# Attention outputs kept with features on partitions and projected by group, with scores three rounds ahead of transposes

## The chip, the cores and the metric

The kernel runs on one core of one Trainium2 chip. The metric is the time of one execution on the device in microseconds (us).

## What is computed

Two layers, each an attention mixer with four head groups and a mixture of experts, on x of 512 tokens by 1024 features in float32:

```python
for l in range(DEPTH):
    h = rms_norm(x, attn_norm[l])
    x = x + mixer(h, ...)
    h = rms_norm(x, ffn_norm[l])
    x = x + hier_moe(h, ...)

# in mixer: four groups of 4 heads, 64 features each
o_a = stick_breaking_attention(...)             # group A
o_b = banded_attention(...)                     # group B, window 128, sinks
o_c = gates0 * compressed + gates1 * selected + gates2 * window   # group C
o_d = mla_attention(...)                        # group D, rotary part
o = jnp.stack([o_a, o_b, o_c, o_d], axis=2)     # (B, S, 4, 256)
o = rms_norm(o, out_norm.reshape(4, 256)).reshape(B, S, 1024)
return o @ w_out
```

Each group's 256 features have a root mean square of their own per token. It is a factor per token and group, so it may be put on before or after the product with that group's 256 rows of w_out, as long as the groups' products are summed after it.

## The kernel before

A program for each engine is written out by hand; engines wait for each other through counted semaphores, and each runs its own list in order. All data of a layer stays in SBUF, in x (tokens on partitions, four tiles of 128) and in a large buffer named arena by the profile, which holds the projections, the heads, the outputs and later a ring of six slots for expert weights.

A layer goes: projections of the normed x in seven chunks of columns (TensorE L586), up-projections for group D, attention, output projection (L780), routing, and 32 experts (L810 to L830) whose weights SP loads through the ring (L465). SP also issues the next layer's small parameters (L454, a list of 26 transfers) when the routing is done, ahead of the load for expert 6; the list of the first layer stands ahead of the second chunk of w_in at the start of the program.

Attention is 46 rounds. A round U is a kind, a pair of heads and a tile of 128 queries: 0 to 7 stick-breaking (A), 8 to 15 sliding window (B), 16 and 17 the compressed branch of group C (cmp), 18 to 25 its selected branch (slc), 26 to 37 its window branch (win), with four rounds (lat) that turn the heads of group D between, and 38 to 45 group D. A round is as wide as the keys its queries see, 128 to 512 columns (at most 256 in B). Over U from -2, each engine does its part of several rounds in one iteration:

- TensorE: scores(U+2) (L688, compressed L671), turn(U), which transposes the probabilities (L706, compressed L703), turn_back of the pair of heads that ended at U-2 (L731), values(U-1) (L721, compressed L716). Values give outputs with features on partitions, two heads of 64 in one PSUM bank for 512 tokens. turn_back transposes them into tokens on partitions.
- DVE: logits(U+2), which adds bias and takes the row's maximum (L1264; compressed L1241 to L1244), stick(U+1), a scan and a subtraction (L1275, L1276), and head_out(U-2), which makes the factor 1/sum, for group C times the gate (L1296 to L1301), on a tile of 128 x 8, and multiplies the turned outputs into xoc (L1307, or L1304 and L1305 where a branch is added).
- ACT (all through the helper line L889): the copy of the outputs from PSUM into oT ahead of turn_back, the exponentials of round U+1 into prb (four buffers, two rounds of two sides), the sigmoids of U+2, and the copies of the transposed probabilities of U.
- POOL: powers for the norms (L1506), and in the middle of attention the norm and the rotation of group D's queries and keys, twice one product after another: L1538 and L1539 over 128 x 1536, six smaller ones L1542 to L1547.

ACT sums squares of the outputs group by group. The roots of groups A, B and C (L1552) and their product with the outputs (L1555, one POOL instruction over 128 x 3072) run at the end of attention, while TensorE does its last rounds. After the last turn_back, head_out of group D, four squares, a mean (L1110), a power, DVE's scale L1348 and 32 transposes L558 follow; eight evictions apply out_norm (g_out) and give hT. Then L780 multiplies: for each token tile and half of D eight matmuls accumulate over all 1024 features in one of three PSUM banks, and DVE adds the bank to x (L1359). As tiles finish, they are transposed (L577) and give router logits (L774).

w_out is one transfer of 4 MB over all 128 partitions, issued when the values of round 37 are done; the loads for experts 0 and 1 follow it on SP. That of expert 4 waits for the last turn_back, those of 2 and 3 for the end of L780.

In the profile a matmul shows as two records and a transpose as one, so that "x16" of L721 are eight matmuls and "x8" of L706 eight transposes.

## Time and profile before

| | us |
|---|---|
| median of 3 runs | 1405.04 |
| range of the runs | 1404.22 to 1405.08 |
| the profiled execution, its own time | 1404.35 |
| its span | 1402.4 |
| TensorE busy | 1182.6 (84%) |
| DVE busy | 442.1 (32%) |
| ACT busy | 315.5 (22%) |
| POOL busy | 244.3 (17%) |

The profile is one execution. Matmuls are pipelined, so the sum of their durations is larger than the time from start to start, and a busy TensorE need not be at its peak. Line numbers are those of the kernel before. In layer 1 the attention's scores begin at 207.75 and its last values end at 330.03; layer 2 shows the same pattern from 893.45 on.

### The profile page before, as it was taken

How to read it: one execution, taken by the hardware profiler on the slowest of the kernel's cores; microseconds unless marked ns; L12 is line 12 of the kernel's file. 1: busy time of each engine (PE TensorE's matmuls, PEld its weight loads, DVE VectorE, ACT ScalarE, POOL GpSimd, SP SyncE). 2: the span in 40 equal slices, each digit the busy share in tenths (PEclk: the TensorE clock that was granted, in tenths of full speed). 3: DMA queues.
4: the chain of work that ended last, by engine and by line, in shares of the span. 5: the costliest groups of instructions: out<-in, count | busy, mean ns of one | idle time of the engine just before them, and what ended most of it. 6: DMA issues, size and time to landing. Idle time of an engine off the chain costs nothing.

```text
span 1402.4 us, 17522 instructions
## 1 busy us (share of the span) xinstructions
PE 1182.6 (84%) x6878; PEld 702.4 (50%) x6878; DVE 442.1 (32%) x1019; ACT 315.5 (22%) x923; POOL 244.3 (17%) x219
## 2 busy tenths in 40 slices
PE   4999998796985998788879999788969589987783
PEld 2555565464454554444445566455645455544441
DVE  1111228664124221111230211677531422211123
ACT  2111136574120000000020111466811200000000
POOL 0110000702001222221110110043010033222210
PEclk9999999898996999999979999989989689999997
DMA  6321400018037999999752151000540769999995
GB/s 206 113 90 45 103 1 1 1 36 355 15 134 236 374 379 394 392 386 387 309 205 90 54 124 15 0 1 1 216 174 31 299 245 387 387 385 392 391 375 197
DMA packets 84319, 278.12 MB, mean 198 GB/s; under 512 B 20095, under 2 KB 42623, under 8 KB 66572
## 3 DMA queue, kind: packets, MB, share of 16 engines
q1 hardware_dynamic: 71628, 251.21, 48.2%
q0 software_dynamic: 11456, 21.58, 4.7%
q10 hardware_dynamic: 1152, 4.19, 0.7%
q8 instruction: 56, 0.92, 0.3%
q14 instruction: 27, 0.22, 0.0%
HBM read 271.12 MB, written 23.11 MB: 210 GB/s over the span
## 4 chain that ended last, share of the span: by engine, by line
PE 64%; DMA 18%; DVE 6%; SPq 6%; issue 3%; ACT 2%; POOL 1%; POOLq 0%; DVEq 0%; ACTq 0%
PE ps L586 21%; DMA arena<-in_moe_w_up 15%; PE ps L818 10%; PE ps L780 8%; SPq L465 5%; PE ps L688 4%; PE ps L830 3%; PE ps L721 3%; PE ps L706 3%; PE ps L810 3%; PE ps L558 2%; DMA arena<-expert_out 1%; DVE arena L1275 1%; PE ps L774 1%; SPq L454 1%
## 5 line engine op out<-in xcount | busy, mean ns | idle before, releaser
L818 PE MATMUL ps<-arena,hT 128*64 128x256 f32 x2048 | 270.1, 397 | 57.5 <-DMA arena<-in_moe_w_up 55.7
L586 PE MATMUL ps<-arena,hT 128*128 128x384 f32 (+1 forms) x896 | 295.7, 491 | 4.9 <-ACT hT L889 4.6
L586 PEld LDWEIGHTS ps<-arena,hT 128*128 128x128 f32 x896 | 171.8, 193 | 120.3 <-issue 10.7
L818 PEld LDWEIGHTS ps<-arena,hT 128*64 128x64 f32 x2048 | 136.3, 140 | 164.3 <-DMA arena<-in_moe_w_up 86.2
L889 ACT ACTIVATE sq<-ps 128x128 f32<-128x128 f32 x128 | 35.6, 278 | 503.1 <-PE ps L824 279.2
L1566 POOL DMA_INDIRECT expert_out<-sq,to_row x64 | 65.0, 1016 | 362.2 <-DVE sq L1467 320.2
L1456 DVE TENSOR_TENSOR hT<-ps,g_ffn 128x512 f32<-128x512 f32 x66 | 45.6, 692 | 258.5 <-PE ps L810 258.5
L830 PE MATMUL ps<-arena,sq 128*64 128x512 f32 x512 | 120.8, 592 | 0.9 <-ACT sq L889 0.9
L780 PE MATMUL ps<-arena,hT 128*128 128x512 f32 x256 | 112.3, 594 | 1.8 <-ACT hT L889 1.8
L889 ACT ACTIVATE arena<-ps 128x512 f32<-128x512 f32 (+4 forms) x234 | 92.8, 446 | 78.0 <-PE ps L706 20.8
L1506 POOL TENSOR_TENSOR rs<-ss,neghalf 128x8 f32<-128x8 f32 (+4 forms) x14 | 36.9, 2637 | 338.7 <-DVE ss L1110 338.7
L688 PE MATMUL ps<-arena 64*128 64x256 f32 (+7 forms) x320 | 74.0, 485 | 10.3 <-DVE hT L1244 6.7
L780 PEld LDWEIGHTS ps<-arena,hT 128*128 128x128 f32 x256 | 47.7, 190 | 57.6 <-issue 55.5
L706 PE MATMUL ps<-con,hT 128*128 128x128 f32 x376 | 62.7, 294 | 13.8 <-DVE hT L1276 12.4
L889 ACT ACTIVATE hT<-hT,mrow 128x256 f32<-128x256 f32 (+3 forms) x128 | 67.9, 536 | 11.6 <-DVE mrow L1264 11.4
L1467 DVE COPY sq<-ps 128x512 f32<-128x512 f32 x64 | 44.2, 691 | 77.0 <-PE ps L830 77.0
L706 PEld LDWEIGHTS ps<-con,hT 128*128 128x128 f32 x376 | 42.7, 146 | 46.2 <-DVE hT L1276 22.0
L810 PE MATMUL ps<-con,hT 64*128 64x64 f32 x400 | 54.8, 280 | 9.9 <-DMA hT<-expert_in,of_token 9.9
L810 PEld LDWEIGHTS ps<-con,hT 64*128 64x128 f32 x400 | 47.8, 200 | 30.1 <-issue 19.9
L1561 POOL DMA_INDIRECT hT<-expert_in,of_token x50 | 48.2, 965 | 73.5 <-DVE of_token L1441 47.4
L830 PEld LDWEIGHTS ps<-arena,sq 128*64 128x64 f32 x512 | 36.8, 137 | 46.6 <-issue 37.7
L889 ACT ACTIVATE arena<-ps,rsx 128x384 f32<-128x384 f32 (+3 forms) x40 | 17.8, 481 | 183.5 <-PE ps L586 183.5
(213 smaller groups left out, 1097.2 us busy)
## 6 DMA issues: line engine op xcount, KB each, us to landing
arena<-in_moe_w_gate SPq DMA_DIRECT2D x64, 1024.0 KB, 21.8
arena<-in_moe_w_up SPq DMA_DIRECT2D x64, 1024.0 KB, 26.2
arena<-in_moe_w_down SPq DMA_DIRECT2D x64, 1024.0 KB, 25.4
arena<-in_w_in SPq DMA_DIRECT2D x12, 1536.0 KB, 7.3
arena<-in_w_out SPq DMA_DIRECT2D x2, 4096.0 KB, 13.3
arena<-expert_out SPq DMA_DIRECT2D x8, 1024.0 KB, 8.1
arena<-in_nsa_cmp_w SPq DMA_DIRECT2D x4, 1024.0 KB, 14.8
expert_in<-arena ACTq DMA_DIRECT2D x8, 512.0 KB, 2.9
```

What stands on the lines that cost most here:

```text
L465: sp.dma_start(dst, src).then_inc(s_[s], 16)
L586: ins = mm(ps[:, t, 0:n], hTc[:, k, t * P:(t + 1) * P], win[c % 2][:, k, 0:n], start=k == 0, stop=k == KC - 1)
L688: after(mm(ps[:, banks[side], 0:n], q_of(kind, p, i, side), k_of(kind, p, i, n, side), start=True, stop=True), "scores")
L706: ins = nc.tensor.transpose(ps[:, 4 + side, c0:c0 + P], prb[(2 * U + side) % 4][:, c0:c0 + P], ident)
L780: ins = mm(ps[:, j % 3, :], hTc[:, k, j // 2 * P:(j // 2 + 1) * P], w_o[:, k, j % 2 * 512:(j % 2 + 1) * 512], start=k == 0, stop=k == KC - 1)
L810: ins = nc.tensor.transpose(ps[:, 4 + s % 2, k * S:(k + 1) * S], xe[s % 4][:, k::KC], con[0:S, C_ID:C_ID + S])
L818: ins = mm(ps[c * S:(c + 1) * S, 2 + s % 2, 0:FH].rearrange("p (g f) -> p g f", g=2), xeT[s % 2][:, k, :], ring_gu[s % NRING][:, :, k, c * ...
L830: ins = mm(ps[hf * S:(hf + 1) * S, (0, 6)[s % 2], :], aT[:, s % 2, c, :], ring_d[s % NRING][:, c, hf * 512:(hf + 1) * 512], start=c == 0, ...
L889: return nc.scalar.activation(out_, in_, f, **kw)
L1456: return V.tensor_tensor(xeT[s], ps[:, 4 + s, :].rearrange("p (k s) -> p k s", k=KC), bc(g_ffn[:, :].unsqueeze(2), [P, KC, S]), ALU.mult)
L1561: pool.indirect_dma_start(xe[e % 4], None, xn_rows, bass.IndirectOffsetOnAxis(ap=of_token[0:S, e:e + 1], axis=0), bounds_check=T - 1, oob_ ...
L1566: pool.indirect_dma_start(y_rows, bass.IndirectOffsetOnAxis(ap=to_row[:, e:e + 1], axis=0), ye[e % 4], None, bounds_check=4 * T - 1, oob_i ...
```

## The change

Outputs of attention are never turned back. A buffer oc holds them as 8 chunks of 128 features by 512 tokens. For group A, ACT copies the values out of PSUM with the gain g_out as scale and squares them for the sum. For the other groups, DVE makes the factors (factors, one iteration after the pair's last round), TensorE spreads them over 64 partitions a head (spread: 8 matmuls with the broadcast factor column as weights and the identity as the other operand, into bank 7), and DVE multiplies oT with that bank (apply). ACT squares the result one iteration later, and POOL applies the gain per chunk (gain_of, tensor_scalar 128 x 512). The sums of squares over the 256 features are TensorE matmuls with one column (group_sums). DVE makes the mean (group_mean) and POOL the power (root_of_group).

The output projection has 32 units (tile, half, group) of two matmuls. Groups are no longer summed in PSUM: DVE's scalar_tensor_tensor scales each unit by the group's root and adds it to x. Units 0 and 1 are placed ahead of the last values.

Scores and logits run three rounds ahead (U+3), exponentials and sticks two (U+2). w_out is loaded by group and by half of the partitions, in 8 transfers, since features now lie on partitions in another order. out_norm comes as 4 small transfers into rows of cpos, and is transposed with it. Below, after the diff's core, are two places in the order of instructions.

```diff
-                (g_out[:, :], of("out_norm").rearrange("o (p k) -> p (o k)", k=KC)),
+                *[(cpos[CMP_L + 2 * g:CMP_L + 2 * g + 2, :].rearrange("p (s c) -> p s c", s=2),
+                   of("out_norm").rearrange("o (g p s c) -> g (o p) s c" if g in (0, 3) else "o (g s p c) -> g (o p) s c", g=4, p=2, s=2)[g])
+                  for g in range(4)],
...
+        SUMS_AT = {R_GRP_A + 3: 0, R_GRP_B + 5: 1, R_GRP_C + 4: 2}
...
                 sp.wait_ge(s_["pv"], at("pv", upto(has_values, R_GRP_C, 1)))
-                load(w_o, a["w_out"][bass.ds(l, 1)].rearrange("o (p k) n -> p (o k) n", k=KC), "wout_in")
+                for g in range(4):
+                    for side, r in enumerate(HALVES):
+                        load(w_o[r, 2 * g:2 * g + 2, :], by_chunk(a["w_out"][bass.ds(l, 1)], g, side), "wout_in")
...
-                sp.wait_ge(s_["oT_mm"], at("oT_mm", pairs_upto(NRD - 1)))
+                sp.wait_ge(s_["head_out"], at("head_out", OUTS))
                 gate_up(4)
                 down(4)
...
-                def turn_back(pp):
-
-                    pe.wait_ge(s_["oT_rdy"], at("oT_rdy", pp + 1))
...
+                def spread(U):
+
+                    q = out_no(U)
+                    pe.wait_ge(s_["fac_rdy"], at("fac_rdy", q + 1))
+                    if q:
+                        pe.wait_ge(s_["head_out"], at("head_out", q))
...
+                    for t in range(NT):
+                        for side in range(2):
+                            c = 2 * t + side
+                            ins = mm(ps[HALVES[side], 7, t * P:(t + 1) * P], den2[:, c:c + 1].broadcast_to([P, HD]), ident, start=True, stop=True)
+                    after(ins, "oT_mm")
+
+                def group_sums(g):
...
-                for U in range(-2, NRD + 3):
...
+                for U in range(-3, NRD + 3):
                     if ends_pair(U - 2):
                         pp = pair_no(U - 2)
                         act.wait_ge(s_["pv"], at("pv", upto(has_values, U - 2, 1)))
-                        if pp >= 2:
-                            act.wait_ge(s_["oT_mm"], at("oT_mm", pp - 1))
-                        after(A(oT[pp % 2], ps[:, 6, :], ACT.Identity), "oT_rdy")
-                    if has_exp(U + 1):
-                        probs(U + 1)
-                    if is_stick(U + 2):
-                        stay(U + 2)
+                        if rounds[U - 2][0] == "A":
+                            k = chunk_of(U - 2)
+                            A(oc[:, k, :], ps[:, 6, :], ACT.Identity, scale=g_out[:, k:k + 1])
+                            square(k, ps[:, 6, :])
...
+                        else:
+                            q = out_no(U - 2)
+                            if q >= 2:
+                                act.wait_ge(s_["head_out"], at("head_out", q - 1))
+                            after(A(oT[q % 2], ps[:, 6, :], ACT.Identity), "oT_rdy")
+                    if 0 <= U - 3 and squared_late(U - 3):
+                        act.wait_ge(s_["head_out"], at("head_out", out_no(U - 3) + 1))
+                        square(chunk_of(U - 3), oc[:, chunk_of(U - 3), :])
+                    if has_exp(U + 2):
+                        probs(U + 2)
+                    if is_stick(U + 3):
+                        stay(U + 3)
                     if 0 <= U < NRD:
                         copy_probs(U)
...
+                def apply(U):
+
+                    kind = rounds[U][0]
+                    q, dst = out_no(U), oc[:, chunk_of(U), :]
+                    dve.wait_ge(s_["oT_rdy"], at("oT_rdy", q + 3))
+                    dve.wait_ge(s_["oT_mm"], at("oT_mm", q + 1))
                     if kind in ("slc", "win"):
-                        link(V.tensor_tensor(otmp, src, f, ALU.mult))
+                        link(V.tensor_tensor(otmp, oT[q % 2], ps[:, 7, :], ALU.mult))
                         after(V.tensor_tensor(dst, dst, otmp, ALU.add), "head_out")
                     else:
-                        after(V.tensor_tensor(dst, src, f, ALU.mult), "head_out")
-                    dve.wait_ge(s_["head_out"], at("head_out", pp + 1))
-                for U in range(-2, NRD + 3):
-                    if plain(U + 2):
-                        logits(U + 2)
-                    if is_stick(U + 1):
-                        stick(U + 1)
-                    if ends_pair(U - 2):
-                        head_out(U - 2)
+                        after(V.tensor_tensor(dst, oT[q % 2], ps[:, 7, :], ALU.mult), "head_out")
+                    dve.wait_ge(s_["head_out"], at("head_out", q + 1))
...
+                for U in range(-3, NRD + 3):
+                    if plain(U + 3):
+                        logits(U + 3)
+                    if is_stick(U + 2):
+                        stick(U + 2)
+                    if 0 <= U - 2 and scaled_out(U - 2):
+                        apply(U - 2)
+                    if 0 <= U - 1 and scaled_out(U - 1):
+                        factors(U - 1)
+                    if U - 1 in SUMS_AT:
+                        group_mean(SUMS_AT[U - 1])
...
+                for n, (t, h, g) in enumerate(units):
+                    dve.wait_ge(s_["rs_rdy"], at("rs_rdy", R_GRP[g]))
+                    dve.wait_ge(s_["wo_mm"], at("wo_mm", n + 1))
...
+                    after(V.scalar_tensor_tensor(xs, ps[:, n % 3, :], rs[:, 32 + 4 * t + g:33 + 4 * t + g], xs, ALU.mult, ALU.add), "wo_ev")
...
-                pool.wait_ge(s_["ms_rdy"], at("ms_rdy", R_G))
-                after(G.tensor_tensor(by_group(rs), by_group(ss), by_group(neghalf), ALU.pow), "rs_rdy")
-                pool.wait_ge(s_["rs_rdy"], at("rs_rdy", R_G))
-                og = xo[:, :].rearrange("p (t g c) -> p t g c", t=NT, g=4)[:, :, 0:3, :]
-                after(G.tensor_tensor(og, og, by_group(rs).unsqueeze(3).broadcast_to([P, NT, 3, 256]), ALU.mult), "og_rdy")
-                rsqrt(R_O, rs[:, 35:48:4], ss[:, 35:48:4], P, NT)
+                pool.wait_ge(s_["ev_act"], at("ev_act", G_POS[0] + 1))
+                for g in range(1, 4):
+                    gain_of(2 * g)
+                    gain_of(2 * g + 1)
+                    root_of_group(g)
```

TensorE at the end of attention, from the turn of round 43 on, before. L731 is turn_back, L558 are the transposes into hT, L780 is the output projection.

```order
L706 MATMUL ps<-con,hT 128x128 x4
L731 MATMUL ps<-con,arena 128x128 x4
L721 MATMUL ps<-arena,sq 64x128 x2
L706 MATMUL ps<-con,hT 128x128 x6
L721 MATMUL ps<-arena,sq 64x128 x4
L706 MATMUL ps<-con,hT 128x128 x8
L721 MATMUL ps<-arena,sq 64x128 x14
L731 MATMUL ps<-con,arena 128x128 x4
L558 MATMUL ps<-con,arena 128x128 x32
L780 MATMUL ps<-arena,hT 128x512 x24
```

The same place after. L743 is turn, L758 is values, L772 is spread, L799 are the projection's matmuls by unit and L784 is a group's sums of squares.

```order
L743 MATMUL ps<-con,hT 128x128 x4
L772 MATMUL ps<-con,den 64x128 x8
L758 MATMUL ps<-arena,sq 64x128 x2
L743 MATMUL ps<-con,hT 128x128 x6
L758 MATMUL ps<-arena,sq 64x128 x4
L743 MATMUL ps<-con,hT 128x128 x8
L758 MATMUL ps<-arena,sq 64x128 x6
L799 MATMUL ps<-arena 128x512 x4
L758 MATMUL ps<-arena,sq 64x128 x8
L772 MATMUL ps<-con,den 64x128 x8
L799 MATMUL ps<-arena 128x512 x10
L784 MATMUL ps<-ones,sq 128x1 x8
L799 MATMUL ps<-arena 128x512 x18
```

The 32 transposes are gone, four matmuls of the projection stand ahead of the last values, and one spread stands between those values and the other units, with the last group's sums behind five of them.

TensorE in the middle, at the turn of the compressed round and the start of the selected branch, with its waits, before. L703 and L716 are the compressed branch's turn and values, L731 is turn_back, and head_out, oT_rdy and cmpT_ev are given by DVE and ACT.

```order
L703 MATMUL ps<-con,sq 128x128 [waits probs_sm,probT_ev]
L703 MATMUL ps<-con,sq 128x128 x3
L721 MATMUL ps<-arena 64x128 [waits probT_ev]
L721 MATMUL ps<-arena 64x128 x3
L688 MATMUL ps<-arena 128x256 [waits logits]
L688 MATMUL ps<-arena 128x256
L731 MATMUL ps<-con,arena 128x128 [waits cmpT_ev,head_out,oT_rdy]
L731 MATMUL ps<-con,arena 128x128 x3
L716 MATMUL ps<-arena,vblk 128x512 [waits probT_ev,oT_rdy]
L688 MATMUL ps<-arena 128x384 [waits logits]
L688 MATMUL ps<-arena 128x384
L706 MATMUL ps<-con,hT 128x128 [waits probT_ev,probs_sm] x2
```

After, from the same turn on (now L740), where scores are L725, values of the compressed branch L753 and spread L772. fac_rdy is given by DVE's factors.

```order
L740 MATMUL ps<-con,sq 128x128 [waits probs_sm,probT_ev]
L740 MATMUL ps<-con,sq 128x128 x3
L758 MATMUL ps<-arena 64x128 [waits probT_ev]
L758 MATMUL ps<-arena 64x128 x3
L725 MATMUL ps<-arena 128x384 [waits logits]
L725 MATMUL ps<-arena 128x384
L772 MATMUL ps<-con,den 64x128 [waits head_out,fac_rdy]
L772 MATMUL ps<-con,den 64x128 x7
L753 MATMUL ps<-arena,vblk 128x512 [waits probT_ev,oT_rdy]
L725 MATMUL ps<-arena 128x512 [waits logits]
L725 MATMUL ps<-arena 128x512
L743 MATMUL ps<-con,hT 128x128 [waits probT_ev,probs_sm] x2
```

The scores ahead of the turn back of the second window pair are those of a round later, and where four transposes waited for the last outputs (oT_rdy) and for the use of the ones before, eight matmuls now wait for the factors and for that use.

## Rows read from the trace of the kernel before

**Rows 1.** The page, the chain that ended last, by line.
```profile
PE ps L586 21%; DMA arena<-in_moe_w_up 15%; PE ps L818 10%; PE ps L780 8%; SPq L465 5%; PE ps L688 4%; PE ps L830 3%; PE ps L721 3%; PE ps L706 3%; PE ps L810 3%; PE ps L558 2%; DMA arena<-expert_out 1%; DVE arena L1275 1%; PE ps L774 1%; SPq L454 1%
```

**Rows 2.** Stretches of layer 1: length, busy (instructions) by engine, clock, DMA share.
```profile
core 0: us, PE busy (x) PEld busy (x) DVE busy (x) ACT busy (x) POOL busy (x), PEclk, DMA share, GB/s
...
220.00:236.00 16.00, 13.36 (x99) 8.26 (x97) 13.48 (x28) 9.05 (x22) 0.00 (x0) 0.80 0.00 1
...
249.20:271.40 22.20, 14.52 (x80) 8.31 (x78) 17.38 (x36) 10.14 (x34) 21.65 (x15) 0.76 0.00 1
271.40:303.80 32.40, 32.01 (x275) 22.04 (x273) 20.91 (x69) 24.32 (x81) 1.82 (x3) 0.96 0.01 2
...
348.20:409.60 61.40, 61.40 (x187) 30.78 (x187) 6.81 (x14) 9.98 (x21) 1.67 (x3) 1.00 0.06 26
```

**Rows 3.** Timeline at attention's end: start, us, engine, line, operation, idle before.
```profile
328.13 1.90 PE L721 MATMUL ps<-arena,sq 128*64 128x128 f32 x28
...
330.48 5.32 POOL L1555 TENSOR_TENSOR arena<-arena,rs 128x3072 f32<-128x3072 f32 x1
...
330.73 0.66 PE L731 MATMUL ps<-con,arena 128*128 128x128 f32 x4 [0.70 <-ACT arena L889]
...
331.42 4.40 DVE L1297 TENSOR_SCALAR den<-den 128x8 f32<-128x8 f32 x1 [3.38 <-PE ps L731]
...
336.09 0.69 DVE L1307 TENSOR_TENSOR arena<-ps,den 128x512 f32<-128x512 f32 x1
...
338.88 1.02 POOL L1506 TENSOR_TENSOR rs<-ss,neghalf 128x4 f32<-128x4 f32 x1 [3.08 <-DVE ss L1110]
339.93 1.23 DVE L1348 TENSOR_TENSOR arena<-arena,rs 128x1024 f32<-128x1024 f32 x1 [1.13 <-POOL rs L1506]
...
341.26 6.00 PE L558 MATMUL ps<-con,arena 128*128 128x128 f32 x32 [9.87 <-issue]
...
348.15 1.10 PE L780 MATMUL ps<-arena,hT 128*128 128x512 f32 x2 [0.89 <-ACT hT L889]
```

**Rows 4.** Timeline, TensorE's widest scores, transposes and values, and router logits.
```profile
293.27 1.13 PE L688 MATMUL ps<-arena 64*128 64x512 f32 x4 [0.29 <-DVE mrow L1264]
...
297.24 1.09 PE L706 MATMUL ps<-con,hT 128*128 128x128 f32 x8
...
299.07 1.09 PE L721 MATMUL ps<-arena 128*64 128x128 f32 x16
...
409.39 1.87 PE L774 MATMUL ps<-w_rt,hT 128*128 128x36 f32 x16
```

**Rows 5.** Timeline of the middle of attention, TensorE and DVE.
```profile
255.00 0.80 PE L688 MATMUL ps<-arena 64*128 64x128 f32 x4 [3.36 <-DVE hT L1244]
...
265.74 3.22 DVE L1301 TENSOR_TENSOR den<-den,gates 128x8 f32<-128x8 f32 x1
...
269.78 1.09 PE L731 MATMUL ps<-con,arena 128*128 128x128 f32 x4 [4.32 <-issue]
```

**Rows 6.** Waits from 207 to 272: in total, times, longest.
```profile
PE ps L706 <- DVE hT L1276: 6.1, 7, 2.0
```

**Rows 7.** ACT's groups in attention of layer 1: busy us, mean ns, idle.
```profile
L889 ACT ACTIVATE arena<-ps 128x512 f32<-128x512 f32 x33 | 18.8, 596 | 11.5 <-PE ps L721 5.4 <-PE ps L706 3.0 <-PE ps L716 2.0
...
L889 ACT ACTIVATE hT<-hT,mrow 128x512 f32<-128x512 f32 x12 | 8.5, 717 | 4.8 <-DVE mrow L1264 4.8
```

**Rows 8.** The page, DMA issues: count, KB each, us to landing.
```profile
arena<-in_w_out SPq DMA_DIRECT2D x2, 4096.0 KB, 13.3
```

**Rows 9.** Two stretches: compression weights, and expert weights (columns as rows 2).
```profile
149.00:152.00 3.00, 3.00 (x11) 1.78 (x10) 0.62 (x1) 0.00 (x0) 0.00 (x0) 1.00 1.18 181
...
640.00:688.00 48.00, 40.47 (x275) 21.09 (x273) 9.96 (x18) 3.06 (x11) 8.77 (x9) 0.96 1.02 395
```

**Rows 10.** SP's queue in layer 1.
```profile
311.51 0.33 SPq L465 DMA_DIRECT2D arena<-in_w_out  x1
...
436.44 0.43 SPq L454 DMA_DIRECT2D g_out<-in_out_norm  x1
```

251 lines of the change are left out of this document (137 added, 114 removed).

## Prediction

> **What bounds the kernel now.** The first view is the chain of work that ended last, by line. [rows 1] It says that the end is set by TensorE (the projections at L586, the experts at L818, the output projection at L780, attention at L688, L706 and L721) and, late in each layer, by the stream of expert weights. So an edit in attention or ahead of the output projection counts when it changes what TensorE does or waits for. The experts come after routing, which comes after the output projection, so a saving there moves the rest of the layer forward whole: of the expert weights only the first slots can be loaded ahead, and the others wait for slots that the same work frees.
>
> The second view is the table by stretch of layer 1. [rows 2] From 220 to 236 TensorE is busy for 13.36 of 16 us, from 249.2 to 271.4 for 14.52 of 22.2 us at a granted clock of 0.76; from 271.4 to 303.8 and in the output projection it has no gap. Two stretches of attention have air in them, and the rest pays in full for each matmul added.
>
> The third view is the timeline of attention's end. [rows 3] Attention's last values end at 328.13 + 1.90 = 330.03, and the first L780 starts at 348.15: 18.1 us in which TensorE does four transposes (L731) and 32 (L558), 6.66 us, and waits 11.4. Here a chain over four engines ends last: copy, transposes back, DVE's factors L1297 (4.40 us for 8 columns, because POOL's L1555 runs until 335.80), the multiply L1307, ACT's squares, the mean, POOL's power, the scale L1348, the 32 transposes, and their evictions. Layer 2 repeats the pattern.
>
> **The change part by part**, per layer first.
>
> *The end of attention.* The output projection is cut into 32 units of two matmuls of 512 columns, one unit for a token tile, a half of D and a head group. It multiplies outputs that were never turned back, and the group's root is put on by DVE at eviction. So the 18.1 us go. What stands between the last values and the units now is the last spread (8 matmuls). It waits for factors(45), which needs only the exponentials' sums and is queued on DVE an iteration early, so I give it no wait. A spread has the form of the widest values (16 records from SBUF, 64 columns of weights): 1.09. [rows 4] The squares' sum of the last group, 8 matmuls of one column, also goes onto TensorE: 16 records like those of L774 at 1.87. [rows 4] I take the L774 row, since there too the weight loads of 128 columns set the pace. Units 0 and 1 run ahead of the last values; they are only moved. The end of attention is thus 1.1 + 1.9 - 18.1 = **-15.1 us**.
>
> What hides the rest of the last group's chain (spread, multiply 0.69, square, gain on POOL, sums, root 1.02) is units 2 to 11, which need only groups 0 to 2. A unit is at most 1/32 of the 61.4 us stretch [rows 2], 1.92 us, and without the transposes and logits in that stretch about 1.7; ten of them are 17 us against a chain of some 7 us, so this cover holds. DVE's eviction of a unit, 0.69 for 512 columns as in L1307 [rows 3], is under the 1.7 us of a unit, and with three banks it hides; there are 32 of them now instead of 8, and 32 x 0.69 = 22 us fit under 55. If the root of group 3 were late, DVE would stop at the first unit of group 3 and TensorE three units behind that.
>
> *Attention's own TensorE work.* Ten spreads of 1.09 take the place of twelve turns back of 0.66 at most (the four last of these I have counted above, so eleven here and nine spreads): 9.8 - 7.3 = +2.5. Three sums of squares at 1.87 are +5.6. [rows 3, 4] Where TensorE has no gap, all this is on the path: **+8.1**.
>
> *The lead.* Scores to exponentials go three rounds ahead of the transposes instead of two. In the stick-breaking rounds transposes wait for DVE's subtraction L1276, 6.1 us in 7 waits. [rows 6] DVE itself is nearly full there (13.48 of 16 us [rows 2]), so a longer lead can only take away what comes from the start and from lumps; the two head copies of group A (0.69 each, like L1307) leave DVE too. The bounds are 0 and -6.1; I take **-2.5**, two fifths, because DVE's load stays.
>
> *The middle.* Between 249.2 and 271.4 TensorE waits 3.36 us at 255.00 for the logits of the compressed round, and 4.32 us at 269.78 for head_out, whose L1301 takes 3.22 us for 8 columns. [rows 5] Both are DVE's small operations held up while POOL does the rope's wide products. With the change the compressed scores come one round sooner against the rope's start, and a turn back no longer waits for the whole of head_out. But factors(U), with the same L1297 and L1301 forms, still sit in that stretch and every spread waits for them, and apply waits behind them on DVE. The ends are all of 7.7 us gone and one blocked operation more (3.22 here, 4.40 at the end [rows 3, 5]); I take **-1.5**. I take so little because POOL's chain is as long as before and two of the spreads fall into it.
>
> *Removed from the side engines.* Twelve squares of 256 columns on ACT, L1555 on POOL (5.32) and the power L1552 go; six gains of 512 columns on POOL come. None is on the path before the tail, since ACT is not full (two widest exponentials and two copies are 1.43 + 1.19 = 2.6 us [rows 7]). Nothing counted.
>
> *DMA issues.* out_norm arrives in 4 small transfers instead of one, 3 more in a row on SP, each 0.43 and 0.04 to the next. [rows 10] They stand in the list of parameters ahead of the router's weights, for which the program's first work waits, and ahead of the load of expert 6, behind which the stream runs at a share of 1.02 of the DMA engines. [rows 9] So each list costs 3 x 0.47 = 1.4 in full: **+2.8** in the program. w_out now comes as 8 transfers of 512 KB on 64 partitions each, 7 more issues (3.3 us) ahead of the experts' loads. Before, it was issued at 311.51 [rows 10] and landed 13.3 us later [rows 8]; first use was at 348.15, 36.6 us after. Now the first use is unit 0, ahead of the last values: 328.13 - 311.51 = 16.6, plus the added spreads and the third sum (about 2.5), so 19 us after issue. At the rate of before it is there in time. I count nothing, and take the other end as a rival.
>
> **The sum.** Per layer -15.1 + 8.1 - 2.5 - 1.5 = -11.0; two layers -22.0; with the lists -19.2. I add 2 us in all for new short waits in the rounds that have no gap now, since ACT's exponential of round U+2 now shares its buffer with the probabilities that turn(U) reads; the bound for these is in the rivals. That makes -17.2. The profiled execution itself took 1404.35 us, so 1387.2 for one like it; the median of the runs is 0.7 above that, so **1388**.
>
> **The rivals.**
>
> *w_out arrives late.* For it: the expert weights, on all partitions, move at 395 GB/s, while the compression weights, on 64 partitions, move at 181 GB/s with the engines' share at 1.18. [rows 9] Against it: those are rows of 512 bytes, which alone can explain the rate, and here both halves are in the queue at once. At 181 GB/s the 4.19 MB take 23.2 us and, were it a tenth better, 21; against 19 us the first unit waits 2 to 5 us for it and the clock may fall once in that wait, 1 to 2 more. Two layers: +4 to +14, so 1392 to 1402.
> The Trainium skill (SBUF - State Buffer, section "Door 1: The DMA port swizzle") says that a transfer onto 64 partitions of one half reaches 8 of SBUF's 16 ports, which speaks against this change; by it, this rival's time would hold unless the two halves overlap. The 181 GB/s of the row agrees in size, without telling the ports from the short rows.
>
> *The locks move into the spreads.* DVE's factors for the second window pair and the compressed pairs fall into the rope's products, each one held some 3 us as L1301 is now, while a spread and behind it values and scores wait. For it: factors have both of the forms that were blocked. Against it: a spread comes one iteration after its factors. If two blocks per layer fall on the path where I took one of the old waits as partly gone, the middle is +1.5 to +3.5 instead of -1.5: 1394 to 1398.
> The Trainium skill (same page, section "Who interferes with whom") says that DVE and GpSimd share one port pair as an exclusive lock, and that an operation of DVE with one SBUF input and one from PSUM stays out of it; by that the multiply in apply is free and the factors and the addition are not. The 3.22 and 4.40 us of blocked 8-column operations agree with it.
>
> *The air goes entirely.* If both waits in the middle go and the stick phase runs ahead, the layer gains 7.7 + 4 instead of 4.0: about -7 more in each layer less what DVE still needs, 1373 to 1380.
>
> *The exponentials become the bound, and the kernel is slower.* exp(U+2) waits for turn(U), then copy(U) stands behind it on ACT, and turn(U+1) waits for that copy. For the widest rounds ACT needs two exponentials and a copy between two turns, 1.43 + 0.60 = 2.0 us [rows 7], and handing over; TensorE has half of a turn, values and scores in between, 0.55 + 1.09 + 1.13 = 2.8 us [rows 4]. So it is hidden by some 0.6 us. In the rounds that end a pair ACT has a copy and a square more (1.2), but TensorE has a spread more (1.09). It begins to cost once hand-overs and mixed widths eat more than that; the sign turns when 32 softmax rounds cost 17.2/64 = 0.27 us each on the path in both layers. If they cost 0.4 each, with the clock falling at the added gaps, the time is 1388 + 26 = 1414. Against it is the slack above.
>
> *The change doesn't do what it says.* The order of the instructions shows that it does: the last group's factors and the 32 transposes are gone and units stand in front of the last values. I give it nothing.
>
> **The numbers.** Forecast, with its neighbours from the bounds of the lead and the middle (1381 to 1393): 0.50. w_out late: 0.18. Locks in the spreads: 0.12. The air goes entirely: 0.12. Exponentials as the bound: 0.08, of which half ends above 1407.8. Within 0.2% (which is what a measurement of this kernel can tell from no change) are the lower part of that rival and the top of the late load. The range that holds 8 in 10 is 1376 to 1401. Faster by over 0.2%: 0.91. Within: 0.04. Slower: 0.05.
>
> **What the next profile would show.** Step by step: from the last values to the first unit behind them some 1.1 us, no transposes at L558; ten spreads of about 1.1 and four groups of sums of about 1.9; TensorE's wait for L1276 down from 6.1 to near 3.5; the last values some 4 us later in the layer than the 330.03 of before, less what the start list adds; the expert stream 1.4 us later against its fetch. I am wrong if unit 0 waits for w_out, if a spread waits for DVE more than a microsecond in more than one place, if turns wait for exponentials in the rounds from 271 on, or if sums of one column cost more than 2 us.

## The result and the profile after

| | median | range | 
|---|---|---|
| before | 1405.06 | 1404.19 to 1408.4 (6 runs) |
| changed | 1413.14 | 1408.32 to 1417.46 (6 runs) |

The ratio is 1.0054 (95% interval 1.0035 to 1.0074): the changed kernel is slower by half a per cent, where 1388 was forecast. Its own runs spread over 9 us, twice as wide as before. The profiled execution is the slowest of the six (1417.46, span 1415.7); I use it for where things stand, and medians for what they cost.

The page's chain of the changed kernel, which answers to [rows 1], and its row on w_out, which answers to [rows 8]:

```profile
PE ps L623 21%; DMA arena<-in_moe_w_up 15%; PE ps L882 9%; PE ps L799 8%; SPq L499 6%; PE ps L725 3%; PE ps L743 3%; PE ps L758 3%; PE ps L894 3%; PE ps L874 2%; DVE arena L1340 1%; ACT hT L953 1%; DMA arena<-expert_out 1%; ACT arena L953 1%; PE ps L772 1%
...
arena<-in_w_out SPq DMA_DIRECT2D x16, 512.0 KB, 12.5
```

TensorE has the same places. New is L953, ACT's helper line, which the chain of before did not show, and of which the transposes and values wait. The waits of TensorE, from the first scores to the end of the first units in layer 1 (in total, times, longest), against [rows 5, 6]:

```profile
PE ps L743 <- ACT arena L953: 9.2, 10, 1.5
PE ps L799 <- issue: 4.3, 1, 4.3
PE ps L772 <- DVE den L1362: 3.4, 2, 3.1
PE ps L758 <- ACT arena L953: 2.4, 2, 1.7
PE ps L772 <- DVE den L1358: 1.5, 1, 1.5
...
PE ps L743 <- DVE hT L1341: 0.2, 1, 0.2
```

The wait for the stick, 6.1 us before [rows 6], is 0.2. In its place stand 11.6 us for ACT's copies (L743 and L758), 4.9 us for DVE's factors at the spreads and 4.3 us at the first unit, L799. In layer 2 the copies cost 14.9 us and the first unit 3.0.

The end of attention, timeline of TensorE, against [rows 3]. L784 is a group's sums:

```profile
341.85 0.88 PE L758 MATMUL ps<-arena,sq 128*64 128x128 f32 x12
347.02 6.33 PE L799 MATMUL ps<-arena 128*128 128x512 f32 x8 [4.29 <-issue]
353.28 1.09 PE L758 MATMUL ps<-arena,sq 128*64 128x128 f32 x16
354.20 1.04 PE L772 MATMUL ps<-con,den 128*64 128x128 f32 x16
355.18 8.91 PE L799 MATMUL ps<-arena 128*128 128x512 f32 x20
363.93 1.84 PE L784 MATMUL ps<-ones,sq 128*128 128x1 f32 x16
```

The last values end at 354.37, and the next unit begins at 355.18, 0.8 us later; 18.1 us were there before [rows 3]. So the tail is gone as forecast. The last values come 24.3 us later than 330.03, though: 4.3 are the wait at unit 0, 6.3 the two units themselves (the same eight records take 3.7 in e5 below, at full clock), and 13.9 is attention's growth, where I had 4.1; the first scores come 0.2 earlier.

I call *attention's length* from here on the time from the first scores to the end of the last values in layer 1's profile, without the wait at unit 0 and without the first two units: 122.3 us before, 354.37 - 207.54 - 4.29 - 6.33 = 136.2 in the changed kernel.

### The profile page after: what moved, and what is told of

The parts are those of the page before. It is cut to its first block, busy times and chain, and to the rows that moved or that the text cites. A ratio compares the mean times of both kernels' runs of the same rounds, so it can differ in the third digit from the quotient of the medians.

```text
span 1415.7 us, 18286 instructions
## 1 busy us (share of the span) xinstructions
PE 1207.0 (85%) x7166; PEld 718.4 (51%) x7166; DVE 454.9 (32%) x1057; ACT 306.7 (22%) x867; POOL 251.4 (18%) x233
## 3 DMA queue, kind: packets, MB, share of 16 engines
q10 hardware_dynamic: 1152, 4.19, 0.7%
## 4 chain that ended last, share of the span: by engine, by line
PE 61%; DMA 17%; SPq 8%; DVE 7%; ACT 3%; issue 3%; ACTq 0%; POOLq 0%; DVEq 0%
PE ps L623 21%; DMA arena<-in_moe_w_up 15%; PE ps L882 9%; PE ps L799 8%; SPq L499 6%; PE ps L725 3%; PE ps L743 3%; PE ps L758 3%; PE ps L894 3%; PE ps L874 2%; DVE arena L1340 1%; ACT hT L953 1%; DMA arena<-expert_out 1%; ACT arena L953 1%; PE ps L772 1%
## 5 line engine op out<-in xcount | busy, mean ns | idle before, releaser
L882 PE MATMUL ps<-arena,hT 128*64 128x256 f32 x2048 | 275.1, 403 | 54.3 <-DMA arena<-in_moe_w_up 52.4
L623 PEld LDWEIGHTS ps<-arena,hT 128*128 128x128 f32 x896 | 172.3, 194 | 121.7 <-issue 12.1
L953 ACT ACTIVATE sq<-ps 128x128 f32<-128x128 f32 (+1 forms) x132 | 37.8, 287 | 505.1 <-PE ps L888 279.5
L799 PE MATMUL ps<-arena 128*128 128x512 f32 x256 | 117.8, 615 | 7.3 <-issue 7.3
L1576 POOL TENSOR_TENSOR rs<-ss,neghalf 128x4 f32<-128x4 f32 (+4 forms) x20 | 43.1, 2156 | 363.6 <-DVE ss L1175 363.6
L953 ACT ACTIVATE arena<-ps 128x128 f32<-128x128 f32 (+3 forms) x230 | 88.4, 433 | 70.5 <-PE ps L758 22.1
L953 ACT ACTIVATE hT<-hT,mrow 128x256 f32<-128x256 f32 (+3 forms) x128 | 68.2, 534 | 68.2 <-PE ps L743 45.5
L743 PE MATMUL ps<-con,hT 128*128 128x128 f32 x376 | 63.4, 299 | 21.7 <-ACT arena L953 20.9
L799 PEld LDWEIGHTS ps<-arena 128*128 128x128 f32 x256 | 48.8, 196 | 64.7 <-issue 64.7
L725 PE MATMUL ps<-arena 64*128 64x256 f32 (+7 forms) x320 | 75.4, 493 | 3.1 <-DVE arena L1291 1.9
L743 PEld LDWEIGHTS ps<-con,hT 128*128 128x128 f32 x376 | 44.9, 150 | 50.9 <-issue 18.9
L1427 DVE SCALAR_TENSOR_TENSOR x<-ps,rs,x 128x512 f32<-128x512 f32 x64 | 47.7, 750 | 65.9 <-PE ps L799 61.1
```

The source lines that it names most:

```text
L623: ins = mm(ps[:, t, 0:n], hTc[:, k, t * P:(t + 1) * P], win[c % 2][:, k, 0:n], start=k == 0, stop=k == KC - 1)
L725: after(mm(ps[:, banks[side], 0:n], q_of(kind, p, i, side), k_of(kind, p, i, n, side), start=True, stop=True), "scores")
L743: ins = nc.tensor.transpose(ps[:, 4 + side, c0:c0 + P], prb[(2 * U + side) % 4][:, c0:c0 + P], ident)
L799: ins = mm(ps[:, n % 3, :], oc[:, 2 * g + p, t * P:(t + 1) * P], w_o[:, 2 * g + p, h * 512:(h + 1) * 512], start=p == 0, stop=p == 1)
L882: ins = mm(ps[c * S:(c + 1) * S, 2 + s % 2, 0:FH].rearrange("p (g f) -> p g f", g=2), xeT[s % 2][:, k, :], ring_gu[s % NRING][:, :, k, c * ...
L953: return nc.scalar.activation(out_, in_, f, **kw)
```

## The experiments

All times are medians of runs taken beside runs of the kernel before, which had medians of 1405.0 to 1406.4.

| run | edit | us | ratio to before, 95% | attention's length |
|---|---|---|---|---|
| before | | 1405.1 | | 122.3 |
| changed | | 1413.1 | 1.0054 [1.0035, 1.0074] | 136.2 |
| e1 | changed, copies first on ACT | 1399.6 | 0.9956 [0.9941, 0.9970] | 128.2 |
| e2 | changed, w_out in 6 transfers on 128 partitions | 1478.6 | 1.0521 [1.0501, 1.0541] | |
| e3 | changed, lead of two | 1415.0 | 1.0070 [1.0045, 1.0094] | 142.0 |
| e4 | before, lead of three | 1403.0 | 0.9977 [0.9964, 0.9991] | 121.1 |
| e5 | e1, w_out in one transfer | 1390.1 | 0.9889 [0.9868, 0.9911] | 126.9 |
| e6 | e1, w_out mixed | 1393.1 | 0.9907 [0.9892, 0.9923] | 131.2 |
| e7 | e4, copies first | 1392.2 | 0.9903 [0.9887, 0.9919] | 113.9 |
| e8 | e3, copies first | 1415.2 | 1.0071 [1.0055, 1.0087] | 140.9 |
| e9 | e6, wide sums | 1390.2 | 0.9878 [0.9857, 0.9899] | 125.5 |
| e10 | e6, 16 transfers of out_norm | 1395.1 | 0.9925 [0.9902, 0.9947] | 128.8 |
| e11 | e6, a quarter of the sums of A to C | 1381.7 | 0.9822 [0.9797, 0.9847] | 120.5 |
| e12 | e6, a quarter of each spread | 1393.9 | 0.9910 [0.9889, 0.9931] | 129.3 |
| e13 | changed, copies ahead of the sigmoids alone | 1416.6 | 1.0079 [1.0054, 1.0104] | 138.2 |
| e14 | changed, copies ahead of the exponentials alone | 1398.8 | 0.9956 [0.9937, 0.9974] | 128.2 |
| e15 | e9, POOL's wide products cut in four | 1373.1 | 0.9780 [0.9754, 0.9806] | 119.4 |
| e16 | e7, POOL cut | 1392.9 | 0.9905 [0.9883, 0.9927] | 118.6 |
| e17 | before, POOL cut | 1393.7 | 0.9917 [0.9901, 0.9932] | 115.3 |
| e18 | changed, POOL cut | 1401.5 | 0.9968 [0.9948, 0.9987] | 129.1 |

e6, e10, e5 and e1 have the same program in attention, and their lengths lie from 126.9 to 131.2: a single profile tells a length to some 2 us either way, since the clock falls in other places from run to run. e5 lays the rows of w_out on partitions where their features are not, e11 leaves out the sums of three token tiles in four, and e12 their factors: these three compute another output and serve only to price a part. Where an edit adds lines, the line numbers behind it shift (turn is L743 in the changed kernel and L747 in e6, e9 and e15; spread is L772 and L776).

### The order on ACT

The edit of e1:

```diff
+                    if 0 <= U < NRD:
+                        copy_probs(U)
                     if has_exp(U + 2):
                         probs(U + 2)
                     if is_stick(U + 3):
                         stay(U + 3)
-                    if 0 <= U < NRD:
-                        copy_probs(U)
```

> The changed kernel with one edit on ACT: the copies of round U's transposed probabilities stand ahead of the exponentials of U+2 and the sigmoids of U+3. Theory 1 (the lead puts waiting work ahead of the copies: in the changed kernel TensorE waits for ACT's copies 12.5 us in layer 1's attention and 15.8 in layer 2's, and the clock halves behind some of these waits): those waits fall below 4 us a layer, the last values come 8 to 12 us earlier in each layer, and part of it is eaten by the wait for w_out, which gets longer. Time 1397 to 1405. Rival (ACT is simply full, or the spreads and the port locks carry the loss): no change within 2 us.

Measured 1399.6, 13.5 us less than the changed kernel and less than the kernel before. TensorE's waits in layer 1 of e1:

```profile
PE ps L799 <- issue: 3.3, 1, 3.3
PE ps L743 <- ACT arena L953: 2.8, 4, 1.1
PE ps L772 <- DVE den L1358: 2.5, 1, 2.5
...
PE ps L758 <- ACT arena L953: 0.2, 1, 0.2
```

For ACT's copies it waits 3.0 us (2.8 and 0.2) instead of 11.6. What the old order did shows in the changed kernel's timeline, ACT and TensorE at round 30:

```profile
300.32 0.82 PE L743 MATMUL ps<-con,hT 128*128 128x128 f32 x6
300.91 0.72 ACT L953 ACTIVATE hT<-hT,mrow 128x512 f32<-128x512 f32 x1 [2.15 <-PE ps L743]
...
301.07 0.49 PE L725 MATMUL ps<-arena 64*128 64x128 f32 x4
...
301.63 0.71 ACT L953 ACTIVATE hT<-hT,mrow 128x512 f32<-128x512 f32 x1
...
302.33 0.84 ACT L953 ACTIVATE arena<-ps 128x384 f32<-128x384 f32 x2
...
303.23 0.88 PE L758 MATMUL ps<-arena 128*64 128x128 f32 x12 [1.67 <-ACT arena L953]
...
304.69 1.97 PE L743 MATMUL ps<-con,hT 128*128 128x128 f32 x8
```

The exponentials of a round of 512 columns may start only when the transposes L743 have read the buffer that they share (300.91), and take until 302.3; the copies of the transposes, which could have started at the same moment, stand behind them, and values (303.23) wait 1.67 us with only 0.49 us of scores in between. Round 31 turns heads of D and brings no transposes of its own, so none stand in between either. Behind the wait the next eight transposes take 1.97 us instead of 1.09 [rows 4], at half clock:

```profile
304.70:306.60 1.90, 1.90 (x12) 1.57 (x10) 0.78 (x4) 0.49 (x2) 0.00 (x0) 0.50 0.00 0
```

Only two of the twelve waits for copies are of this kind, 2.4 us. The other ten, 9.2 us, are of transposes, between the other rounds, most of them behind rounds of 128 or 256 columns. The third round of group D is one:

```profile
312.94 0.44 PE L758 MATMUL ps<-arena 128*64 128x128 f32 x4
313.31 1.13 PE L725 MATMUL ps<-arena 96*128 96x256 f32 x4
315.83 0.84 PE L743 MATMUL ps<-con,hT 128*128 128x128 f32 x6 [1.39 <-ACT arena L953]
```

e13 and e14 part the two kinds of work ahead of the copies. The edit of e14 is the one of e1 with the sigmoids left in front; e13 has exponentials, copies, sigmoids.

> The changed kernel (1413.1) with ACT's order in an iteration: exponentials of U+2, then the copies of U, then the sigmoids of U+3. It parts the gain of the copies first (13.5 us) into its two causes. If the exponentials' wait for turn(U) is the cause (the rival of the prediction, and the waits from 298 on in layer 1), the stick rounds alone gain: 2.4 us a layer at most there, 1408 to 1413. If the sigmoids' wait for DVE's stick of U+1 were the main cause: 1400 to 1404.

> The changed kernel with ACT's order: sigmoids of U+3, then the copies of U, then the exponentials of U+2. The counterpart: if the exponentials ahead of the copies are the main cause, 1400 to 1406; if the sigmoids are, 1410 or more.

e14 gives all of e1 (1398.8, a little better than its 1400 to 1406), and e13 gives nothing: 1416.6 lies above both of its ranges. The cause is the exponentials ahead of the copies. They wait for the transposes, and then hold ACT just when the copies could start. It is not the sigmoids behind DVE's stick.

### The lead

e3 sets the loops of the changed kernel back to -2 and every U+3 to U+2, U+2 to U+1 on the three engines; e4 does the reverse in the kernel before; e7 and e8 add the copies first to these.

> The changed kernel with the lead taken back: scores and logits at U+2, exponentials and sticks at U+1, and all the rest as changed. Theory 1: the waits for ACT's copies go, as in the run with the copies first, but TensorE waits for DVE's stick again as in the kernel before (6.1 us a layer). Time 1401 to 1408, faster than the changed kernel. Rival (the lead pays for itself and the spreads cost): slower than 1413 by 3 to 8 us.

> The kernel before with the lead alone: loops from -3, scores and logits at U+3, exponentials and sticks at U+2, outputs and projection as before. Theory 1: it shows the same waits for ACT's copies (some 10 us a layer), and gives back at most 4 us a layer at the sticks: 1412 to 1422. Rival (the lead is a gain, the loss is in the outputs' new form): 1396 to 1402.

> The kernel before with the lead of three rounds and the copies first on ACT. Theory 1: the waits for ACT's copies, 12.4 us in layer 1 with the lead alone, fall below 4 us, and the time falls below 1403 by 8 to 14: 1389 to 1395, as far below the kernel before as the lead is worth without its cost. Rival (the waits in the lead alone hide others of the same length): 1400 to 1404.

> The changed kernel with the lead of two rounds and the copies first. In the run with the lead of two and the old order TensorE waits 5.1 us for ACT's copies, 5.6 for the sticks, 4.1 for the compressed logits and 3.6 for a factor in layer 1. Theory 1: only the first of these goes, 6 to 12 us less in the program than 1415: 1403 to 1409; the other waits belong to the lead. Rival (order alone does it, the lead is worth nothing): within 3 us of 1399.6.

Without the lead the outputs' new form needs 1415.0, so neither expectation of e3 holds: it is not faster than the changed kernel, and not clearly slower. With the old order the lead is worth 3 us in the kernel before (e4, where the interval just leaves out no change, and where both expectations missed: I had thought that the lead alone would cost 6 to 16) and 2 in the changed one, which is not clear of the noise. The lead and the copies first are together worth 14 in the kernel before (e7, as expected), and with the copies first the lead is worth 16 in the changed one (e8 against e1). The order alone is worth nothing with a lead of two: e8's 1415.2 misses its own 1403 to 1409 as well as the rival, that order alone does it. In e3 the exponentials of U+1 find their buffer free, with no wait of ACT for transposes ahead of them where the changed kernel has 21.4 us in 19 waits. And what TensorE no longer waits for the copies it waits for the exponentials, here e3 and then e8:

```profile
PE ps L743 <- ACT arena L953: 3.3, 4, 1.1
...
PE ps L743 <- ACT hT L953: 3.0, 5, 0.9
```

So a lead of three on buffers for two pays in full only when nothing that others need stands behind the instruction that waits for the buffer.

### The load of w_out

The DMA share and rate in the changed kernel, in stretches of 3 us, as the last two columns (length, busy by engine, clock first):

```profile
323.00:326.00 3.00, 3.00 (x41) 2.39 (x37) 1.12 (x10) 2.99 (x10) 0.00 (x0) 1.00 0.16 38
...
332.00:335.00 3.00, 3.00 (x17) 2.04 (x17) 0.61 (x1) 0.42 (x1) 0.00 (x0) 1.00 1.03 217
...
341.00:344.00 3.00, 1.73 (x20) 1.32 (x19) 0.00 (x0) 1.08 (x2) 0.82 (x1) 1.00 1.03 220
...
347.00:350.00 3.00, 2.98 (x4) 1.45 (x5) 0.00 (x0) 0.00 (x0) 0.00 (x0) 0.50 1.00 415
```

While w_out is on its way onto 64 partitions at a time, 217 to 220 GB/s is all that a full share of the engines moves; with the experts' weights on 128 partitions behind it, it is 415. That is half, as the Trainium skill says of one half's ports (SBUF - State Buffer, "Door 1: The DMA port swizzle"), and halves issued in turn don't add up, which it says too ("Can I just issue two DMAs to hit both halves?"). The issues begin at 323.63, but until 326 only 38 GB/s move, 0.1 MB. The rest of the 4.19 MB takes 18.5 us at 220, so by this estimate it is there at about 344.6 at the earliest. Unit 0 is due at 342.7 and starts at 347.02. And the two units then begin at a clock of 0.50.

> The changed kernel with w_out loaded in 6 transfers onto all 128 partitions each (two chunks at once for groups A and D, one chunk each for B and C), in place of 8 onto 64 partitions. Theory 2 (the half-partition form sets the rate, 218 to 225 GB/s at a full share of the engines): the load moves at over 350 GB/s and is done in 13 us, TensorE's waits of 4.3 and 3.0 us before the first unit go, and with them the half clock in the first two units (2.9 and 1.9 us): 12 us less, 1401. Rival (the number of transfers or the row order sets the rate): the rate stays near 220 GB/s and the time near 1413.

e2's edit, for groups B and C, where a chunk's rows lie in two runs of 64:

```diff
+                        for p in range(2):
+                            load(w_o[:, 2 * g + p, :], rows.rearrange("o (g s p c) n -> g p (o s) c n", g=4, s=2, p=2)[g, p], "wout_in")
```

It is 66 us slower than the changed kernel, outside both expectations. One stretch tells how:

```profile
330.00:345.00 15.00, 11.44 (x114) 8.59 (x111) 3.05 (x12) 8.63 (x24) 2.61 (x2) 1.00 0.13 54
```

A transfer whose source has an outermost dimension of 2 uses 0.13 of the engines, two of 16, and moves 54 GB/s; TensorE waits 35.7 us for the first unit. Group A's, with 128 rows outermost, reached 407 GB/s just ahead. The Trainium skill has this rule as well (DMA: Bandwidth & Descriptors, "Why a DMA increments its semaphore by 16 and not by 1"): the number of engines divides the size of the slowest dimension. The run tells nothing for or against the half rate, so two others followed.

> The changed kernel with the copies first on ACT, and w_out loaded as before in a single transfer over all 128 partitions. The rows of w_out then don't belong to the features that lie on the partitions, so this kernel computes another output; its work is the same in amount. Theory 2 (loads onto half the partitions run at half the rate, and unit 0 waits for them: 3.3 us and 1.9 us of half clock a layer in the run with the copies first): the load runs at over 350 GB/s, both go, 10 us less than 1399.6: 1388 to 1391. Rival (the first units come too early for any load): the wait stays above 2 us a layer, 1395 or more.

> The changed kernel with the copies first, and w_out for the same rows in 6 transfers: groups A and D 1 MB each onto all 128 partitions, groups B and C by halves as in the change; the first two units wait for group A alone, the others for all. Theory 2: the load takes about 2.6 + 4.8 + 4.8 + 2.6 = 15 us instead of 19, unit 0 waits for nothing, nor does unit 2: 1389 to 1392. Rival (the first units are not held by the load but by what stands before it): no change against 1399.6.

e5, with the load of before, has no wait at unit 0 and gives 1390.1, 9.5 us below e1. e6 keeps each row of w_out with its features and gives 6.5 of them (1393.1, just above its 1389 to 1392): A's 1 MB first, a semaphore of its own for it, B and C by halves, D at last.

```diff
+                    if g in (0, 3):
+                        load(w_o[:, 2 * g:2 * g + 2, :], rows.rearrange("o (g p q) n -> g q (o p) n", g=4, p=2)[g], "wout_in" if g else "wout_a")
```

### What the new form costs in attention

e5 against e7 (same lead, same order, same load) is 126.9 against 113.9: the new form costs 13.0 us of attention, give or take the 2 us of a single profile, where its matmuls were priced at 8.1. TensorE's waits for factors in e5 are 5.1 us, which is about the difference. In the whole program the form is worth only 2.1 there, within the intervals.

> The kernel with the copies first and w_out in 6 transfers (1393.1), with the four sums of squares as matmuls of 128 equal columns instead of one. Theory 3 (a sum of one-column matmuls pulls the clock down: in the changed kernel matmuls run at half clock for some 3 us behind each of the first two sums of layer 1, and group C's is followed by one at half clock in one layer): as long per matmul (1.9 us for 16 records of 128-column weights), clock up, 3 to 8 us less: 1385 to 1390. Rival (the clock falls for the waits ahead, whatever the columns): within 2 us of 1393.

> The same base (1393.1), with the sums of squares of groups A, B and C reduced from 8 matmuls to 2; the roots of all tiles are then those of the first, so the output is another. 18 matmuls a layer less at 0.24 us: 8.4 us in two layers if each is on the path in full: 1385; by theory 3, with the clock's share, 1380 to 1383. Rival (they fill gaps): 1390 or more.

> The same base (1393.1), with each spread reduced from 8 matmuls to 2, so that three token tiles out of four get no right factor and the output is another. 60 matmuls a layer less at 0.13 us: 15.3 us in two layers if the spreads are on the path in full and the waits for their factors (5.6 us in layer 1) stay: 1378. If the spread also gives time that hides ACT's work, or DVE's factors end last, less goes: 1382 to 1388.

> The same base (1393.1), with out_norm's transfers 16 instead of 4 in each list of parameters (the 12 added ones repeat the first four into rows that nothing reads). By the prediction's step each transfer in a list costs 0.47 us in full, in both lists: 24 more cost 11.3 us: 1404. Rival (the start list is hidden, since the first scores came at 207.54 against 207.75 with three more transfers in it): only the list ahead of expert 6 costs, 5.6 us: 1399. Second rival (both hidden): 1393.

e9 has ones[:, :] in place of ones[:, 0:1]. It is 2.9 us below e6, with intervals that overlap: the clock's part in the sums is not settled. The sums themselves are on the path: a fourth of them left (e11) gives 11.4 us for 36 matmuls, more than their 8.4; e11's own runs spread over 10 us, so the excess is not clear of the noise. The spreads are not, or something takes their place at once: e12 leaves out 60 matmuls a layer and gains nothing (1393.9, above both of its expectations). Its profile shows longer waits for the factors (4.7 us for L1368 against 3.4 in e6) and this, around group B's sums:

```profile
270.00:276.00 6.00, 6.00 (x31) 4.69 (x29) 0.85 (x5) 1.74 (x6) 5.87 (x6) 0.50 0.00 0
276.00:281.00 5.00, 5.00 (x25) 3.58 (x26) 1.12 (x5) 1.20 (x3) 1.03 (x1) 0.50 0.00 0
```

Eleven microseconds without a gap at a clock of 0.50, behind a wait of 3.71 us at a spread; e6 has 0.50 in the first of these stretches and 0.92 in the second. So where TensorE waits for DVE's factors, a part of what is taken from the spreads comes back as wait and half clock. That it is all of it is not shown. e10's 24 added transfers cost 2.0 us, within the intervals, and not 11.3. But the start list is not hidden: in its profile the first scores come 4.7 us later than in e6 (212.07 against 207.34; in the other runs they come between 204.2 and 209.0), and those of layer 2 again 4.7 later (893.61 against 888.88), while the whole span is only 2.4 longer. Where the rest is made up is not shown. The lists' step was priced too high for the program's time.

The factors' waits in the changed kernel, DVE and POOL:

```profile
267.14 3.44 POOL L1617 TENSOR_TENSOR arena<-arena,g_qk 128x1536 f32<-128x1536 f32 x1
267.36 3.24 DVE L1362 TENSOR_TENSOR den<-den,gates 128x8 f32<-128x8 f32 x1
...
270.65 1.76 PE L772 MATMUL ps<-con,den 128*64 128x128 f32 x14 [3.05 <-DVE den L1362]
```

DVE's product of 128 x 8 starts 0.22 us after POOL's L1617 and ends with it, at 270.6; the spread then begins. e15 cuts each of POOL's four products by token tile:

```diff
-                    link(G.tensor_tensor(v, v, rsd[:, :, 4 * j:4 * j + 4].unsqueeze(3).broadcast_to([P, NT, 4, MQK]), ALU.mult))
+                    for t in range(NT):
+                        ins = G.tensor_tensor(v[:, t], v[:, t], rsd[:, t, 4 * j:4 * j + 4].unsqueeze(2).broadcast_to([P, 4, MQK]), ALU.mult)
+                    link(ins)
```

> The kernel with the copies first, w_out in 6 transfers and wide sums (1390.2), with each of POOL's four products of 128 x 1536 in the rotation cut into four of 128 x 384. If DVE's 8-column operations are held for the length of POOL's running instruction, each waits a quarter, TensorE's waits for the factors (5.1 us in layer 1) fall to 1 or 2, and the time falls by 5 to 8 us: 1382 to 1386. Rival (the hold isn't the running instruction, or POOL's end then comes later and ends last): no change, 1388 or more.

1373.1, 17.1 us less than e9 (14 by the ratios to the kernel before), well over the 5 to 8 that I expected. POOL's products and one of DVE's factors in e15:

```profile
252.46 3.89 POOL L1626 TENSOR_TENSOR arena<-arena,g_qk 128x384 f32<-128x384 f32 x4
...
256.76 0.41 DVE L1368 TENSOR_TENSOR den<-den,gates 128x8 f32<-128x8 f32 x1
```

The four pieces take 3.89 us against 3.44. The factor takes 0.41, but it runs behind the pieces, beside one of POOL's small products of 128 x 256 (0.73 us); a factor beside a cut product stands in e18 below. TensorE's waits for factors are down to 0.2 us (L1368):

```profile
PE ps L747 <- ACT arena L959: 3.1, 4, 1.1
PE ps L762 <- ACTq L1097: 1.8, 2, 1.4
PE ps L747 <- DVE hT L1347: 1.5, 3, 0.9
...
PE ps L776 <- DVE den L1368: 0.2, 1, 0.2
```

> The kernel before with the lead of three rounds, the copies first and POOL's four wide products cut into four pieces each, that is the run with 1373.1 without the outputs' new form. In that run TensorE doesn't wait for factors any more, so by the prediction's terms the new form is worth 15.1 - 8.1 = 7 us a layer: this kernel should need 1385 to 1389. Rival (what the new form costs isn't the factors' waits alone): 1373 to 1380.

> The kernel before with only POOL's wide products cut. In it two 8-column operations of DVE are held 2.5 and 3.2 us in layer 1's middle and TensorE waits 3.4 and 4.3 us behind them; if the hold goes, 5 to 14 us in two layers: 1391 to 1400. Rival: the lead of two hides nothing else either and the time stays above 1402.

> The changed kernel (1413.1) with only POOL's wide products cut into four. Its waits for the factors are 4.9 us in layer 1 and some 3.3 in layer 2. If they end last where they stand, 8 to 14 us go: 1399 to 1405. Rival (with the exponentials ahead of the copies, the time comes back at the next wait for ACT, as in the kernel before with the lead and the cut): 1409 or more.

e18 is the changed kernel with this one edit, so its rows stand against those of 267.14 and 267.36 above:

```profile
262.11 3.18 POOL L1617 TENSOR_TENSOR arena<-arena,rs 128x384 f32<-128x384 f32 x4
...
264.80 0.51 DVE L1362 TENSOR_TENSOR den<-den,gates 128x8 f32<-128x8 f32 x1
```

The factor starts while the fourth piece runs and ends with it again, at 265.3: the hold lasts as long as the product that runs, 0.51 us in place of 3.24.

The cut is worth 12.3 us in the kernel before (e17) and 11.6 in the changed one (e18), both as expected and against both rivals, but nothing once the kernel before has the lead and the order (e16 against e7; 1392.9 lies outside both expectations of e16). In e7 DVE's product is still held, 3.25 us at 263.40, but TensorE waits for it nowhere: the lead or the cut, either takes away most of the same waits of [rows 5], and so the two don't add up. That e16's length is nevertheless 4.7 us over e7's comes with the same waits and a lower clock (0.81 between 236 and 249, where e7 has 1.00). With all four edits the outputs' new form stands at 1373.1 (e15) against 1392.9 (e16): 19.8 us to the good (18 by the ratios), where my terms gave 14. A part of this is not the form's own doing, as in e16 the turns back wait 5.0 us a layer for ACT's copies, 0.7 in the kernel before. So the new form pays once its waits are gone, though its sums still cost what e11 shows.

## Why the prediction was wrong

*The end of attention, -15.1.* Right: -15.5. In the changed kernel 0.8 us lie between the last values and the next unit, and 1.84 us are the sums.

*What hides the last group's chain.* Right: no wait at L799 but the first.

*Attention's own matmuls, +8.1.* The size per item was about right (a spread 1.09, a sum 1.84 to 1.95), and the total was wrong for what it costs: 13.0 with the lead and the copies first (e5 against e7), 19.7 with a lead of two (142.0 against 122.3). The step assumed that only matmuls are added; a spread also adds a wait for factors that POOL can hold, 4.9 us in layer 1, 3.1 and 1.5 of it in two places. The sign for the rival of the locks in the spreads (0.12) was thus met, and taking the hold away gives 11.6 us (e18), more than that rival's 6 to 10.

*The lead, -2.5, and the middle, -1.5.* The waits for the stick went almost wholly (0.2 us), and those of the middle fell from 7.7 to 4.9, so both were gains of the size forecast or better. Together they are worth up to 8.4 us of attention in e7. In the changed kernel they were paid back at ACT.

*The 2 us for short waits on ACT.* This is the step that failed first: I added 2 us in all because the exponentials share their buffer with the probabilities being turned, and the order on ACT cost 13.5 (e1). I had the mechanism as the rival with a chance of 0.08 and cleared it with 2.8 us of TensorE against 2.0 of ACT, all at the widest. But a round's exponentials are those of U+2 and its cover the scores of U+3, and widths go 128 to 512 and round again: at 301 the widest exponentials stand beside the narrowest scores, 0.49 us, the round after brings no transposes, and 1.67 us of wait come out. I also counted one copy, 0.60, where the values wait for the second of two (302.33 to 303.17). A bound at one width is no bound for a cycle of widths. That the rival's 1414 is so near to the 1413.1 is luck: it had all of the loss on ACT.

*w_out, nothing counted.* The rival, with 0.18, is what happened: 4.3 and 3.0 us of wait, and 2.6 and 1.7 us of half clock against e5's units, 11.6 in the profile and 9.5 between e1 and e5. [rows 9] had the rate; I set it aside for the rows of 512 bytes, but the changed kernel's load has rows of 4 KB and runs at half the rate all the same.

*The lists, +2.8.* Too high: 24 more transfers cost 2.0 us, so 6 cost some 0.5, an estimate by e10 that lies inside the noise.

*The sum.* 1388 was missed by 25. Of this 13.5 are the order on ACT and 9.5 the load; e5, which takes away both, stands at 1390.1, and there a dearer new form and a better lead cancel: its closeness to 1388 is in part luck.

*What stays open.* Why e12 gains nothing at all; where e10's late start is made up; and whether sums of one column pull the clock down, where e9's 2.9 us are not clear of the noise.

## What to carry to other kernels

A lead by one round more over buffers of the same number moves a wait onto the engine that fills the buffer; look what is queued behind that wait, and put what others need at once, here the copies, ahead of it. Price such a cycle round by round with the widths that meet, not at one width. Before a layout puts loads onto half the partitions, find the load's first use after the edit, since an edit that shortens the way to it shortens the cover; and keep long instructions of POOL short where DVE's small ones are waited for.

## What the runs showed of the hardware

While POOL runs a product, DVE's product of 128 x 8 is held until that ends: it takes 3.24 us beside one of 128 x 1536, 0.51 beside one of 128 x 384, and 0.17 where POOL is not at work (284.40 in the changed kernel). Cutting costs POOL 0.45 us a product and gave 12.3 and 11.6 us as the only edit, 14 to 17 on top of the others. A transfer with an outermost dimension of two ran at 54 GB/s, and loads onto 64 partitions ran at 217 to 224 GB/s where those onto 128 ran at 415. And a wait can cost twice: behind one of 1.67 us TensorE's next transposes ran at half clock (1.97 against 1.09).
